# Moving sixteen weight columns into a head's padding, and respreading VectorE's and GpSimd's work, in a two-layer decoder trunk

### Which function is being tuned?

```python
h = rms_norm(x, norm_mix[l])
z = h @ w_in[l]                                  # (256, 1024) @ (1024, 3600)
z_ret, z_rwkv, z_gla = _split(z, GROUP_SIZES)
...
# RWKV-7, on z_rwkv
r, k, v, wd, ad, gd = _split(f + (f_prev - f) * mu, RWKV_SIZES)
w = -jax.nn.softplus(-(w_bias + jnp.tanh(wd) @ w_up)) - 0.5
decay = jnp.exp(-jnp.exp(w))
a = jax.nn.sigmoid(a_bias + ad @ a_up)
kk = hs(k * k_k)
kk = kk * lax.rsqrt(jnp.maximum(jnp.sum(kk * kk, axis=-1, keepdims=True), 1e-24))
k = k * (1.0 + (a - 1.0) * k_a)
state = state * w_t + sa * (kk_t * a_t) + v_t * k_t          # each time step
...
# gated linear attention: 4 heads of 48 query/key and 96 value channels, gk_d has 16 columns
gk = jax.nn.log_sigmoid((gk_d @ gk_up + gk_bias)) / GLA_GATE_NORMALIZER
...
x = x + concat[o_ret, o_rwkv, o_gla] @ w_out[l]
x = x + peer_ffn(rms_norm(x, norm_ffn[l]), ...)
```

### What does the change do?

The 16 decay columns of group 5 are added, by GpSimd in the ring buffers, into the 16 zero columns of the first query head of group 6, and quarters 2 and 3 of group 5 are not cast, split or multiplied any more. The rows of the decay's second product are laid out to match, and that product moves from behind group 6 to the middle of group 7. Quarters of groups 6 to 14 sit in the slots turned by two. DVE's low halves of groups 6 to 9 are placed singly between its other work, and its two products of columns and keys with their decays go to GpSimd. The rest of the diff only renumbers semaphores and moves the load pieces of the small weights.

```diff
-XC_PIECES, SM_PIECES, ROW_PIECES = 7, 2, 3
+XC_PIECES, SM_PIECES, ROW_PIECES = 7, 4, 3
+HALF, GKD, GKD_ROW = 5, 16, 48
...
+        def quarters(i):
+
+            return range(2 if i == HALF else 4)
+
+        def quarters_before(i):
+
+            return 4 * i - (2 if i > HALF else 0)
+
+        def place(i, m):
+
+            return (m + 2) % 4 if HALF < i < N_IN else m
...
+                    if n == HALF + 2:
+                        sp.wait_ge(gkd_moved, 1)
                     sp.wait_ge(*freed(N_IN if n == Q_LOAD else n - 2))
                     sp.dma_start(RING[:, n % 2, :], src[n]).then_inc(ring_landed[n % 2], 16)
...
             def split_products(i, bank, k=None):
 
-                for m in range(4):
+                for m in quarters(i):
+                    if i == HALF + 2 and m == 2:
+                        gk_up()
                     pe.wait_ge(*lows_made(i, m))
...
             def gk_up():
 
                 pe.wait_ge(sig_ready, 7)
-                pe.wait_ge(mixed, 6)
+                pe.wait_ge(proj_out, 7)
                 for b in range(2):
-                    mm = pe.matmul(PS[:, 5, b * 256:(b + 1) * 256], SM[0:16, W_GK + b * P:W_GK + (b + 1) * P], FM[0:16, 11, :],
+                    mm = pe.matmul(PS[:, 5, b * 256:(b + 1) * 256], SM[0:64, W_GK + b * P:W_GK + (b + 1) * P], FM[0:64, 11, :],
                                    start=True, stop=True)
...
                 group(6)
-                gk_up()
                 kk_spread()
                 group(7)
...
             def w_split(i):
 
                 landed(i)
-                for m in range(4):
+                if i == HALF + 1:
+                    act.wait_ge(gkd_moved, 1)
+                for m in quarters(i):
                     w_high(i, m)
...
-                    ins = act.copy(RAW[:, g % 2, :, 1:257], ps)
+                    n = 1 if g == HALF else 2
+                    ins = act.copy(RAW[:, g % 2, 0:n, 1:257], ps[:, 0:n, :])
                 elif g == 6:
+                    act.copy(FM[0:64, 11, :], ps[0:64, 0, :])
                     ins = act.mul(GQK[:, 0:2, :], ps, float(GDK) ** -0.5)
...
-                act.wait_ge(ab_ready, 1)
+                act.wait_ge(kkn_read, 1)
                 for i in range(NT):
                     act.wait_ge(vtok_done, i + 1)
...
             def columns_of_b():
 
                 link(dve.tensor_tensor(BT[:, :, :], KKN[:, :, :], SIGA[:, :, 1, :], ALU.mult))
-                dve.tensor_tensor(BT[:, :, :], BT[:, :, :], E2[:, :, :], ALU.mult)
-                link(dve.tensor_tensor(KT[:, :, :], KT[:, :, :], E2[:, :, :], ALU.mult))
-                link(dve.tensor_tensor(STAT[:, 28:31], STAT[:, 28:31], E1[:, :, 0, 128], ALU.mult))
-                dve.sem_inc(ab_ready, 1)
+                dve.sem_inc(kkn_read, 1)
...
                 kk_max()
+                for m in range(3):
+                    w_low(6, m)
                 keys_scaled()
-                w_lows(6)
+                w_low(6, 3)
+                w_low(7, 0)
                 kk_turned()
+                w_low(7, 1)
                 mix(5)
+                w_low(7, 2)
                 bonus()
-                w_lows(7)
+                w_low(7, 3)
+                kk_units()
                 gla_biases()
-                kk_units()
-                rows_of_a()
-                w_lows(8)
+                w_low(8, 0)
+                w_low(8, 1)
+                dve.wait_ge(exp_ready, 1)
+                for c in range(2):
+                    rows_of_a(c)
+                w_low(8, 2)
+                rows_of_a(2)
+                w_low(8, 3)
+                w_low(9, 0)
                 gla_gates()
+                w_low(9, 1)
+                dve.tensor_tensor(STAT[:, 28:31], STAT[:, 28:31], E1[:, :, 0, 128], ALU.mult)
                 columns_of_b()
-                w_lows(9)
+                w_low(9, 2)
+                w_low(9, 3)
                 w_lows(10)
...
                 pool.sem_inc(folded, 1)
+                pool.wait_ge(*loaded(HALF))
+                pool.wait_ge(*loaded(HALF + 1))
+                pads = RING[:, 0, 0:1024].rearrange("p (d n) -> p d n", d=DC)[:, :, GKD_ROW:64]
+                gkd = RING[:, 1, 1024:2048].rearrange("p (d n) -> p d n", d=DC)[:, :, 0:GKD]
+                pool.tensor_tensor(pads, pads, gkd, ALU.add).then_inc(gkd_moved, 1)
+                pool.wait_ge(exp_ready, 1)
+                pool.wait_ge(rk_ready, 1)
+                pool.tensor_tensor(KT[:, :, :], KT[:, :, :], E2[:, :, :], ALU.mult)
                 pool.wait_ge(gcum_ready, 1)
                 pool.wait_ge(proj_out, 8)
                 level_gates(1)
+                pool.wait_ge(kkn_read, 1)
+                link(pool.tensor_tensor(BT[:, :, :], BT[:, :, :], E2[:, :, :], ALU.mult))
+                pool.sem_inc(ab_ready, 1)
                 pool.wait_ge(ab_ready, 1)
```

More of the change, by code:

```diff
@@ L286, in trunk @@
         w_hi, w_lo, w_done = sem("w_hi"), sem("w_lo"), sem("w_done")
+        gkd_moved, kkn_read = sem("gkd_moved"), sem("kkn_read")
         q_out, sc_done, sc_out = sem("q_out"), sem("sc_done"), sem("sc_out")
@@ L302, in trunk @@
         ring_landed = [ring0_landed, ring1_landed]
+        def quarters(i):
[4 more added lines that the diff above has]
+            return (m + 2) % 4 if HALF < i < N_IN else m
         def lows_made(i, m):
-            return w_lo, 4 * i + m + 1
+            return w_lo, quarters_before(i) + m + 1
         def freed(n):
             if n in SPLIT:
-                return lows_made(SPLIT.index(n), 3)
+                return w_lo, quarters_before(SPLIT.index(n) + 1)
             return res_done, n - N_IN + 1
@@ L324, in group_done @@
         def group_done(n):
-            return w_done, 4 * SPLIT.index(n) + 4
+            return w_done, quarters_before(SPLIT.index(n) + 1)
         def u_lows_made(m, j, few):
@@ L355, in param_piece @@
                 if i < SM_PIECES:
-                    w = N_SMALL // SM_PIECES
-                    s = slice(w * i, w * (i + 1))
-                    dma = sp.dma_start(SM[:, s], small[l, :, s])
+                    to, rows_of, s = ((slice(0, P), slice(0, P), slice(0, 384)), (slice(0, P), slice(0, P), slice(384, W_GK)),
+                                      (slice(0, GKD_ROW), slice(GKD, 64), slice(W_GK, N_SMALL)), (slice(GKD_ROW, 64), slice(0, GKD), slice(W_GK, N_SMALL)))[i]
+                    dma = sp.dma_start(SM[to, s], small[l, rows_of, s])
                 elif i < SM_PIECES + XC_PIECES:
@@ L475, in split_products @@
             def split_products(i, bank, k=None):
-                for m in range(4):
+                for m in quarters(i):
+                    if i == HALF + 2 and m == 2:
+                        gk_up()
                     pe.wait_ge(*lows_made(i, m))
-                    w_hi_m = EH[:, m, :].rearrange("p (c n) -> p c n", c=4)
-                    w_lo_m = EL[:, m, :].rearrange("p (c n) -> p c n", c=4)
+                    w_hi_m = EH[:, place(i, m), :].rearrange("p (c n) -> p c n", c=4)
+                    w_lo_m = EL[:, place(i, m), :].rearrange("p (c n) -> p c n", c=4)
                     o = PS[:, bank, m // 2 * 256:(m // 2 + 1) * 256]
@@ L496, in split_rows @@
                         pe.wait_ge(*lows_made(i, m))
-                        w_hi_m = EH[:, m, :].rearrange("p (c n) -> p c n", c=2)
-                        w_lo_m = EL[:, m, :].rearrange("p (c n) -> p c n", c=2)
+                        w_hi_m = EH[:, place(i, m), :].rearrange("p (c n) -> p c n", c=2)
+                        w_lo_m = EL[:, place(i, m), :].rearrange("p (c n) -> p c n", c=2)
                         for c in range(2):
@@ L1094, in w_high @@
             def w_high(i, m):
-                act.wait_ge(w_done, 4 * i - 3 + m)
-                act.copy(EH[:, m, :], whole_block(SPLIT[i])[:, m * 512:(m + 1) * 512]).then_inc(w_hi, 1)
+                act.wait_ge(w_done, quarters_before(i) - (0 if i == N_IN else 3 - m))
+                act.copy(EH[:, place(i, m), :], whole_block(SPLIT[i])[:, m * 512:(m + 1) * 512]).then_inc(w_hi, 1)
             def w_split(i):
                 landed(i)
-                for m in range(4):
+                if i == HALF + 1:
+                    act.wait_ge(gkd_moved, 1)
+                for m in quarters(i):
                     w_high(i, m)
@@ L1134, in u_split @@
                 if first and m < 4:
-                    act.wait_ge(w_done, 4 * len(SPLIT) - 3 + m)
+                    act.wait_ge(w_done, quarters_before(len(SPLIT)) - 3 + m)
                 else:
@@ L1526, in w_low @@
             def w_low(i, m):
-                dve.wait_ge(w_hi, 4 * i + m + 1)
-                dve.tensor_tensor(EL[:, m, :], whole_block(SPLIT[i])[:, m * 512:(m + 1) * 512], EH[:, m, :].bitcast(F32), ALU.subtract).then_inc(w_lo, 1)
+                dve.wait_ge(w_hi, quarters_before(i) + m + 1)
```

(23 more changed lines are left out.)

### What did one profiled run look like?

How to read it: one execution, slowest core, us unless ns; L and a number is a source line. 1 busy time by engine, 2 the same in 40 slices (tenths; PEclk the granted TensorE clock), 3 DMA queues, 4 the chain that set the end, 5 groups by cost and what they waited for, 6 DMA issues and landing times.

```text
span 2024.7 us, 47242 instructions
## 1 busy us (share of the span) xinstructions
PE 2000.3 (99%) x15700; PEld 1833.0 (91%) x15700; DVE 1425.9 (70%) x3078; ACT 1343.6 (66%) x3166; POOL 402.8 (20%) x358
## 2 busy tenths in 40 slices
PE   8999999999999999999999999999999999999998
PEld 8997999999999888888899979999999998888886
DVE  6864589688887666666678554987888876666666
ACT  6742566999999555555576335679999985555554
POOL 0333066322222000000004310763222210000000
PEclk9999999999999999999999999999999999999999
DMA  6422445444444556555543124554444445555554
GB/s 232 141 85 77 165 155 184 162 163 158 164 166 159 190 206 229 197 194 187 195 158 126 65 84 167 174 181 165 166 158 156 163 166 190 198 192 188 195 197 156
DMA packets 49622, 336.76 MB, mean 166 GB/s; under 512 B 5760, under 2 KB 8448, under 8 KB 9600
## 3 DMA queue, kind: packets, MB, share of 16 engines
q1 hardware_dynamic: 49536, 335.62, 48.4%
HBM read 334.54 MB, written 1.05 MB: 166 GB/s over the span
## 4 chain that ended last, share of the span: by engine, by line
PE 95%; DVE 2%; ACT 2%; DMA 1%; issue 0%; ACTq 0%; DVEq 0%
PE ps L916 12%; PE ps L917 12%; PE ps L918 12%; PE ps L947 11%; PE ps L948 11%; PE ps L946 11%; PE ps L486 3%; PE ps L487 3%; PE ps L488 3%; PE ps L926 1%; PE ps L927 1%; PE ps L843 1%; PE ps L502 1%; PE ps L504 1%; PE ps L503 1%; PE ps L619 1%
## 5 line engine op out<-in xcount | busy, mean ns | idle before, releaser
L916 PE MATMUL ps<-h_t_hi,expert_hi 128*128 128x256 f32 x2048 | 590.7, 288 | 0.3
L917 PE MATMUL ps<-h_t_lo,expert_hi 128*128 128x256 f32 x2048 | 578.5, 282 | 0.0
L918 PE MATMUL ps<-h_t_hi,expert_lo 128*128 128x256 f32 x2048 | 578.3, 282 | 0.0
L2133 POOL TENSOR_TENSOR expert_lo<-w_ring,expert_hi 128x512 fp32r<-128x512 f32 x204 | 285.9, 1410 | 684.4 <-ACT expert_hi L1138 683.7
L916 PEld LDWEIGHTS ps<-h_t_hi,expert_hi 128*128 128x128 f32 x2048 | 391.7, 191 | 1.2 <-ACT ps L1149 0.6
L946 PE MATMUL ps<-expert_hi,act_hi 128*128 128x512 f32 x1008 | 392.1, 389 | 0.0
L947 PE MATMUL ps<-expert_lo,act_hi 128*128 128x512 f32 x1008 | 392.1, 389 | 0.0
L948 PE MATMUL ps<-expert_hi,act_lo 128*128 128x512 f32 x1008 | 392.1, 389 | 0.0
L917 PEld LDWEIGHTS ps<-h_t_lo,expert_hi 128*128 128x128 f32 x2048 | 392.0, 191 | 0.0
L918 PEld LDWEIGHTS ps<-h_t_hi,expert_lo 128*128 128x128 f32 x2048 | 391.6, 191 | 0.0
L1138 ACT CAST expert_hi<-w_ring 128x512 fp32r<-128x512 f32 x512 | 307.7, 614 | 85.7 <-PE ps L918 67.7
(11 more groups left out here) (330 smaller groups left out, 3149.8 us busy)
## 6 DMA issues: line engine op xcount, KB each, us to landing
w_ring<-u_t SPq DMA_DIRECT2D x128, 1024.0 KB, 4.9
w_ring<-v_t SPq DMA_DIRECT2D x128, 1024.0 KB, 4.9
w_ring<-w_in SPq DMA_DIRECT2D x30, 1024.0 KB, 5.0
w_ring<-w_q SPq DMA_DIRECT2D x16, 1024.0 KB, 5.0
w_ring<-w_out SPq DMA_DIRECT2D x6, 1024.0 KB, 4.9
big<-xconst SPq DMA_DIRECT2D x14, 238.0 KB, 7.3
big<-w_out SPq DMA_DIRECT2D x2, 1024.0 KB, 4.9
big<-keys SPq DMA_DIRECT2D x2, 1024.0 KB, 6.2
```

The costliest lines, as they stand in the source:

```text
L916: pe.matmul(o, w_hi[:, c, :], HTH[:, d, :], start=d == 0, stop=False)
L917: pe.matmul(o, w_hi[:, c, :], HTL[:, d, :], start=False, stop=False)
L918: mm = pe.matmul(o, w_lo[:, c, :], HTH[:, d, :], start=False, stop=d == DC - 1)
L2133: pool.tensor_tensor(EL[:, m % 4, :], RING[:, m // 4, (m % 4) * 512:(m % 4 + 1) * 512], EH[:, m % 4, :].bitcast(F32), ALU.subtract).then_i ...
```

### How long did it take before?

| | |
|---|---|
| time, median of 3 runs | 2025.55 us (2025.08 to 2026.09) |
| profiled execution | 2026.53 us, span 2024.7 us |
| PE busy | 2000.3 us (99%), 15,700 matmuls |
| DVE busy | 1425.9 us (70%) |
| ACT busy | 1343.6 us (66%) |
| POOL busy | 402.8 us (20%) |
| chain that ended last | PE 95%, DVE 2%, ACT 2%, DMA 1% |
| granted TensorE clock | 0.999 |

### What happened to the run time?

New time over old: 1.0066, so slower.

The changed kernel takes 2039.53 us (median of 4 runs, 2038.26 to 2040.14) against 2025.82 us, a ratio of 1.0066 with a 95% interval of 1.0053 to 1.0079: 13.7 us more. The prediction was 2028.5 us with a range of 2019.5 to 2034. The page after has a span of 2038.4 us, PE 2001.2 us (98%), DVE 1421.4, ACT 1341.7 and POOL 410.1 us; so no engine works longer by more than 8 us, and the chain that ended last gives PE 93% where it had 95%.

What follows compares the result with a forecast made beforehand. PE was taken to bound this stretch, with DVE and ACT just ahead of it. Per layer -2.9 + 1.9 + 0.4 + 2.1 = +1.5 us, +3 us in all, gave 2028.5 us, range 2019.5 to 2034.

Steps and rivals of the forecast that it cites:

- That it would end slower: Whole kernel: slower by over 0.2% had chance 0.42, within 0.2% 0.33, faster by over 0.2% 0.25.
- Leaving out two quarters of group 5 saves 2.9 us of PE a layer: Group 5 on PE: 5.86 us for four quarters, so two fewer save 2.9 us a layer, 5.9 us in both.
- PE waits about 1.9 us for the key norms: Ahead of group 7: DVE makes its first low before turning the key norms, leaving PE idle about 1.9 us.
- Group 8's first low comes 0.4 us late: Start of group 8: gates' first step to casts on ACT takes 3.1 us, so the first low is 0.4 us late.
- In group 8, lows split by the rows of A cost about 2.1 us: Group 8: 2.5 us of A's rows between lows make the third and fourth quarters late by about 2.1 us together.
- In group 9, gates and columns stand between the lows in the same way: Group 9: gates and columns between lows were taken as even with the slow lows there before, adding nothing.
- No term for the clock: Matmuls behind PE's waits: the prediction mentions no change of clock and its sum has no term for one.
- The two products moved off DVE only give slack: Casts, lows and two decay products leaving ACT and DVE only give slack; the whole gain is on PE.
- The sum that was predicted, +1.5 us a layer: Per layer: -2.9 + 1.9 + 0.4 + 2.1 = +1.5 us, +3 us in all.

### Why the prediction missed: right about the mechanism, short by group 9 and the clock

The main cause is the order of DVE's list. With DVE's low halves put back in blocks of four at their old places, and everything else of the change kept, the kernel took 2025.55 us against 2039.53 with the new order and 2025.69 for the kernel before beside it: the order costs 14 us, and the rest of the change together gives nothing. That it would end slower was forecast; by how much was not.

- *Leaving out two quarters of group 5 saves 2.9 us of PE a layer.* Right as work: group 6 begins 3.15 us after group 5 instead of 6.00 (the prediction had read 5.86 from the chain of waits). As a gain it did not last: in the changed kernel it was there at group 6 and went in the waits behind it, and with the old order 2.1 of it went at once, because group 6's first low half stood behind the scaling of the keys.
- *PE waits about 1.9 us for the key norms, because a low half that ACT has not yet cast stands ahead of them on DVE.* Right: 1.8 us. DVE stood idle for 2.56 us in front of that low (55.93 us), and the norms behind it were ready only at 57.4 us. From group 5 to group 8 the layer is 0.8 us shorter; the estimate was 0.6 (2.9 less 1.9 and 0.4).
- *Group 8's first low comes 0.4 us late, because ACT's gates and casts follow a decay product that PE now makes in the middle of group 7.* Right in kind, about 0.2 us: group 8 begins 0.76 us after the start of the last small products ahead of it (67.80 to 68.56), and 0.59 before (68.92 to 69.51).
- *In group 8, lows split by the rows of A cost about 2.1 us.* Right, a little high: the two gaps are 1.2 and 0.6 us, and from group 8 to group 9 it takes 1.7 us longer.
- *In group 9, gates and columns stand between the lows in the same way, taken as even with the slow lows there before.* This is the step that failed. The stretch from group 9's first matmul to the second GLA level copy, a step of DVE behind group 10, grew by 6.0 us a layer, and in it PE waited for a low half three times, 3.8 us together, where it had lost 0.3. DVE was held at group 9's first low until 75.14 us, 2.50 us idle, and did the gates (2.4 us) only then, while PE was coming. The gates had no need to wait: with gates and columns alone moved back ahead of all four lows, the kernel took 2030.67 us, 8.9 of the 13.7 us less. The slow lows of before were slow beside GpSimd, 3.33 us for four, but PE lost only about 0.3 us to them at the second and third quarter; a slow engine whose delay is hidden was set against a delay that is not.
- *No term for the clock.* Of the 6.0 us, 1.8 are PE at half clock: after waits of 1.1 and 1.6 us the granted clock is 0.50 from 82 to 88 us, and matmuls step by 0.21 us instead of 0.12. With extra matmuls in the gaps the clock stayed at 1.00 and that stretch took 18.14 us instead of 19.98. The run times (2038.37 against 2039.53 us) are too scattered to show it, so the 1.8 us rests on the profile alone. The prediction took it that PE comes back from a wait at the speed it had.
- *The two products moved off DVE only give slack.* Half right. With the lows in their old blocks they matter: with the columns moved but both products back on DVE ahead of group 9's lows, the kernel took 2032.43 us, and with them on GpSimd 2025.55. Under the new order one of them runs beside the last two lows of group 9, which take 0.87 and 2.31 us; with both products put on DVE behind those lows, the two took 1.48 us together, and the kernel 2038.61 us. So that overlap is a small part of the loss.

The sum that was predicted, +1.5 us a layer, is near the +0.9 us measured up to group 9; the 6.0 us behind it were left out. The changed kernel loses 6.9 us a layer, 13.8 in two. What stays open is how the 5.0 us that remain with the gates and columns put back (2030.67 against 2025.69) divide by cause. The waits ahead of group 7 and in group 8 stay there. In the profiled execution the first layer then loses 1.5 us to the half clock behind group 8, and the second, at full clock, waits 1.4 us for group 9's third low; neither of the first two steps of the order was undone alone. Nor was the decay's product put back alone, behind group 6: with the lows in their old blocks DVE waits 3.9 us for it (0.35 us in the changed kernel), and what that hides of the 2.9 us a layer is not shown.

### What carries over to other kernels?

Before weaving one engine's work between pieces that wait for another engine, write down when each piece can start at the earliest: in an engine that works in order, a piece placed before its operand is ready stops all that stands behind it, and blocks of such pieces behind independent work may be better than an even mix (here by 14 us). Work taken off the bounding engine is a gain only if its next operand is ready that much earlier; here 2.9 us were saved, and with the old order the next low half came too late for 2.1 of them. Count short waits of PE twice, once as waits and once as a possible half clock behind them (here 3.8 and 1.8 us a layer).

### What was unexpected of the hardware?

- The clock fell though no single wait was long: ahead of 81.7 us PE waited 1.1 us, ran six matmuls and waited 1.6 us. With the gates put back ahead of group 9's lows, waits of 1.2 and 0.6 us in group 8 were followed by a granted clock of 0.53 and 0.62 in the next 4 us; in the changed kernel the same two waits, of the same length, were followed by 1.00. With the old order a wait of 2.1 us at 49.5 us was followed by 1.00 in the first layer, and one of 2.1 us at 1052.7 us in the second layer by 0.73 and 0.50; with the columns moved alone, one of 2.1 us at 48.3 us was followed by 0.59 from 52 to 56 us. So in these rows the same wait sometimes costs the clock and sometimes not. The Trainium skill, "TensorE: Matmul & The Clock Gate", section "What's actually happening", says that the clock is gated between these two levels by how busy PE has recently been, and the rows agree so far: the falls told here came behind waits, and with the waits of groups 8 and 9 filled with matmuls the clock stayed at 1.00.
- A low half on DVE that began at 81.09 us, while GpSimd multiplied two tiles from 80.58 to 82.85 us, ended 0.55 us after GpSimd did: 2.31 us where 0.67 is usual in these rows. The Trainium skill, "SBUF — State Buffer", section "Who interferes with whom", says that a VectorE instruction with two SBUF inputs and a GpSimd instruction that reads SBUF share an interface, and the second one blocks until the first has finished. The trace agrees, with 2.31 us beside 0.67.
